# Banks released in two parts, and other orders of rounding and slab rests around TensorE's projections

### Which function is being tuned?

```python
def memory_kv(mem, g, w_k, w_v):
    mn = rmsnorm(mem, g)
    return ((mn @ w_k).reshape(B, M, X_HEADS, X_DH), (mn @ w_v).reshape(B, M, X_HEADS, X_DH))

def mixer_block(hn, ...):
    (gq, gk, gv, gr, ga, mq, mk, mv, mo, mi, mf, su, za, zb, zc) = split_in(hn @ P['w_in'][l])
    ...
    h_b, c_new, n_new, m_new = mlstm_chunked(q, k, v, log_i, log_f, ...)
    y_c, re_new, im_new = s5_ssm(su, ...)
    ...
```

### What does the change do?

- A filling group's two copies each signal, so the counts of `fl_free` double; the next group in the same banks waits for the first copy before its first two banks and for the second copy before its third bank.
- `act_project`, the plain projections, rounds the slab after the next before it copies the banks out, instead of after.
- Memory keys: the product of key slab 4 comes before the broadcast of the norm instead of after it; ScalarE rounds slab 4 before the root of the norm and slab 5 before the copy of the broadcast; VectorE takes the rests of slabs 4 and 5 earlier accordingly.
- Matrix memory: the transposes of the gate rows wait for three results of ScalarE instead of eight (the eight are waited for before the heads); one slab rest moves behind the first head's decayed keys.

```diff
@@ -262,7 +262,7 @@
             for j in range(first):
                 if j - 4 in FILL_SLAB:
                     g = FILL_SLAB.index(j - 4)
-                    sp.wait_ge(fl_free, g + 1)
+                    sp.wait_ge(fl_free, 2 * g + 2)
                     sp.dma_start(I["spill"][g], staged(g)).then_inc(fl_stored, 16)
                 slab(j)
                 sp_behind_slab(sp, j)
@@ -299,9 +299,11 @@
             nc.vector.tensor_tensor(WL[:, slot], WRAW[:, slot], WH[:, slot].bitcast(F32),
                                     ALU.subtract).then_inc(w_lo, 1)
 
-        def split_step(pe, out, slot, xh, xl, w, k, nk):
+        def split_step(pe, out, slot, xh, xl, w, k, nk, third=None):
 
             for t in range(len(out)):
+                if t == 2 and third is not None:
+                    pe.wait_ge(*third)
                 pe.matmul(out[t], WH[:, slot, w, :], xh(k, t), start=(k == 0), stop=False)
                 pe.matmul(out[t], WH[:, slot, w, :], xl(k, t), start=False, stop=False)
             for t in range(len(out)):
@@ -347,8 +349,9 @@
                     if g < 2:
                         evacuated(pe, G_SU + 3 + g)
                     else:
-                        pe.wait_ge(fl_free, g if g >= 4 else g - 1)
-                last = split_step(pe, banks(fill_bank(g)), FILL_SLAB[g] % 2, xh_cols, xl_cols, k, k, KT)
+                        pe.wait_ge(fl_free, 2 * (g if g >= 4 else g - 1) - 1)
+                third = (fl_free, 2 * (g if g >= 4 else g - 1)) if k == 0 and g >= 2 else None
+                last = split_step(pe, banks(fill_bank(g)), FILL_SLAB[g] % 2, xh_cols, xl_cols, k, k, KT, third)
                 if k == KT - 1:
                     last.then_inc(fl_ready, 1)
 
@@ -362,8 +365,7 @@
             if g:
                 act.wait_ge(fl_stored, 16 * g)
             for to, bank in zip(split3(staged(g)), acc(fill_bank(g))):
-                last = nc.scalar.activation(to, bank, ACT.Copy, scale=FILL_SCALE[g])
-            last.then_inc(fl_free, 1)
+                nc.scalar.activation(to, bank, ACT.Copy, scale=FILL_SCALE[g]).then_inc(fl_free, 1)
 
         def act_fill_hi(act, g):
 
@@ -400,10 +402,10 @@
 
             def one(n, g, slot, gslot, z, half):
                 act.wait_ge(acc_ready, g + 1)
+                act_hi(act, n + 2, slot, half, None)
                 for to, bank in zip(split3(dst[:, bass.ts(z, N)]), acc(gslot)):
                     last = nc.scalar.activation(to, bank, ACT.Copy, scale=scale)
                 last.then_inc(acc_free[gslot], 1)
-                act_hi(act, n + 2, slot, half, None)
             if count > 1:
                 with act.Fori(0, count // 2) as i:
                     for s in range(2):
@@ -587,14 +589,16 @@
             nc.scalar.activation(W(1), W(4), ACT.Exp).then_inc(s5_exp, 1)
             nc.scalar.activation(W(2), W(5), ACT.Sin).then_inc(s5_exp, 1)
             nc.scalar.activation(W(3), W(5), ACT.Sin, scale=0.5).then_inc(s5_exp, 1)
+            hi(4, 3)
             act.wait_ge(norm_pe, 1)
             nc.scalar.activation(NRM[:, 12:14], ps[:, 6, 0:2], ACT.Sqrt, bias=EPSC, scale=1.0 / D).then_inc(norm_act, 1)
-            hi(4, 3)
+            hi(5, 4)
             act.wait_ge(norm_pe, 2)
             nc.scalar.activation(RB[:, 0:MEM], ps[:, 7, 0:MEM], ACT.Copy).then_inc(norm_act, 1)
             square_x(0)
             for n in range(5, 10):
-                hi(n, n - 1)
+                if n > 5:
+                    hi(n, n - 1)
                 square_x(n - 4)
             for n in range(10, 12):
                 hi(n, None, n - 9)
@@ -660,16 +664,18 @@
             for k in range(4, KT):
                 total(k)
             lo(3)
+            lo(4)
             dve.wait_ge(norm_act, 1)
             root_inverse(12, 2)
             diagonals(12, 2).then_inc(norm_dve, 1)
-            lo(4)
+            lo(5)
             dve.wait_ge(norm_act, 2)
             for g in range(4):
                 keys_out(g)
             total_x(0)
             for n in range(5, 9):
-                lo(n)
+                if n > 5:
+                    lo(n)
                 total_x(n - 4)
                 keys_out(n - 1)
             for n in range(9, 12):
@@ -736,9 +742,10 @@
             pe.wait_ge(norm_dve, 8)
             columns(6, (0, 128))
             keys(3)
+            keys(4)
             pe.wait_ge(norm_dve, 9)
             pe.matmul(ps[:, 7, 0:MEM], ONES, SS[:, 0:MEM], start=True, stop=True).then_inc(norm_pe, 1)
-            for g in range(4, KT):
+            for g in range(5, KT):
                 keys(g)
 
             def wide(w, s, kk):
@@ -1111,7 +1118,7 @@
 
         def pe_s5(pe):
             pe_fill(pe, "w")
-            pe.wait_ge(fl_free, 3)
+            pe.wait_ge(fl_free, 6)
             for q in range(4):
                 su = SUT[:, q, 0:T].rearrange("p (n j) -> p j n", j=8)
                 for j in range(8):
@@ -1193,7 +1200,7 @@
                 pe.wait_ge(glu_lo, k + 1)
                 for m in ((1, 0) if k < 3 else (0, 1)):
                     if k == 0 and m == 1:
-                        pe.wait_ge(fl_free, 12)
+                        pe.wait_ge(fl_free, 24)
                     elif k == 0:
                         pe.wait_ge(s5_done, 4)
                     last = step(m, k)
@@ -1487,13 +1494,14 @@
             L(nc.vector.tensor_copy(EMCOL[:, :, :], ps[:, 7, 32:64].rearrange("p (c h) -> p c h", h=4)))
             nc.vector.tensor_copy(ECOL[:, :, :], ps[:, 7, 0:32].rearrange("p (c h) -> p c h", h=4)).then_inc(ml_ecol, 1)
             dve.wait_ge(ml_ecol, 1)
-            dve_project(dve, SL_MV + 3, 1)
             L(nc.vector.memset(V1[:, :, 128:129], 1.0))
             L(nc.vector.memset(CC[:, 0, :], 0.0))
             for h in range(4):
                 dve.wait_ge(ml_pe, ml_at("tr", h + 1))
                 nc.vector.tensor_tensor(KE[:, :, :], two(5), ECOL[:, :, h:h + 1].to_broadcast([128, 8, 128]),
                                         M).then_inc(ml_dve, 1)
+                if h == 0:
+                    dve_project(dve, SL_MV + 3, 1)
                 dve_fill(dve, f"m{h}a")
                 dve.wait_ge(ml_exp, NCH * (h + 1))
                 nc.vector.tensor_tensor(ST[:, :, :], c8(TMP[:, 0, 0:T]), two(5), M).then_inc(ml_dve, 1)
@@ -1555,7 +1563,7 @@
 
         def pe_mlstm(pe):
             pe_project(pe, SL_MV, G_MV, 3)
-            pe.wait_ge(ml_rows, 8)
+            pe.wait_ge(ml_rows, 3)
             for c in range(NCH):
                 pe.transpose(ps[:, 7, 4 * c:4 * c + 4], R[5][:, chunk(c)], IDENT[0:4, 0:4])
                 pe.transpose(ps[:, 7, 32 + 4 * c:36 + 4 * c], R[4][:, chunk(c)], IDENT[0:4, 0:4])
@@ -1566,6 +1574,7 @@
             pe.wait_ge(mk_in, 16)
             pe.wait_ge(mq_in, 16)
             pe.wait_ge(ml_ecol, 1)
+            pe.wait_ge(ml_rows, 8)
             for h in range(4):
                 if h:
                     pe.wait_ge(ml_on, h)
@@ -1915,7 +1924,7 @@
                 dve_fill(dve, f"g{hp}t")
 
         def pe_gla_decay(pe):
-            pe.wait_ge(fl_free, 20)
+            pe.wait_ge(fl_free, 40)
             pe.wait_ge(ml_on, 4)
             pe.wait_ge(consts_in, 32)
             for hp in range(2):
@@ -3539,7 +3548,7 @@
             pe_headnorm(pe, 1)
             pe.wait_ge(gl_oo, 4)
             pe_project(pe, SL_GR, G_GR, 1)
-            pe.wait_ge(fl_free, FILLED)
+            pe.wait_ge(fl_free, 2 * FILLED)
             pe_project(pe, SL_GR + 1, G_GR + 1, 3)
             pe_gates(pe)
             pe_out(pe)
```

### What did one profiled run look like?

The page is one execution under the profiler, slowest core; times in us unless marked ns, Lnnn a source line. Parts: engine busy times, 40 slices in busy tenths (PEclk is TensorE's granted clock), DMA queues, the critical chain, the costliest instruction groups (busy, mean ns, idle before and its releaser), DMA issues. The chain is left out here.

```text
span 2165.9 us, 35604 instructions
## 1 busy us (share of the span) xinstructions
PE 2129.4 (98%) x15116; PEld 2084.3 (96%) x15116; DVE 1247.6 (58%) x1666; ACT 752.8 (35%) x1075; POOL 294.5 (14%) x463
## 2 busy tenths in 40 slices
PE   7999999999999999999999999999999999999998
PEld 7999999999999999999999998999999999999997
DVE  6514756344456364236644232569999999864446
ACT  6313334332422222233322124344444444421113
POOL 6688920000000000000000000000000000000001
PEclk9999999999999999999999999999999999999999
DMA  7322115122422122335322144122222222353222
GB/s 276 124 70 75 60 55 189 46 95 78 150 100 79 69 91 78 118 128 183 124 84 87 41 176 173 69 81 82 74 83 78 73 83 78 104 200 125 88 68 79
DMA packets 66420, 222.81 MB, mean 103 GB/s; under 512 B 7584, under 2 KB 13136, under 8 KB 62576
## 3 DMA queue, kind: packets, MB, share of 16 engines
q1 hardware_dynamic: 46432, 130.15, 18.4%
q0 software_dynamic: 14688, 62.06, 7.7%
q10 hardware_dynamic: 5184, 28.98, 3.4%
HBM read 168.38 MB, written 51.78 MB: 102 GB/s over the span
## 5 line engine op out<-in xcount | busy, mean ns | idle before, releaser
L305 PE MATMUL ps<-XH,WH 128*128 128x352 f32 (+1 forms) x1752 | 567.7, 325 | 4.4 <-ACT STAGE L365 3.1
L306 PE MATMUL ps<-XL,WH 128*128 128x352 f32 (+1 forms) x1560 | 493.0, 321 | 0.0
L308 PE MATMUL ps<-XH,WL 128*128 128x352 f32 (+1 forms) x1752 | 371.9, 320 | 0.0
L305 PEld LDWEIGHTS ps<-XH,WH 128*128 128x128 f32 x1752 | 330.9, 189 | 13.0 <-issue 8.7
L299 DVE TENSOR_TENSOR WL<-WRAW,WH 128x1024 fp32r<-128x1024 f32 x133 | 170.5, 1282 | 270.0 <-ACT WH L294 268.5
L306 PEld LDWEIGHTS ps<-XL,WH 128*128 128x128 f32 x1560 | 295.2, 189 | 0.1
L308 PEld LDWEIGHTS ps<-XH,WL 128*128 128x128 f32 x1752 | 293.5, 189 | 0.0
L294 ACT ACTIVATE WH<-WRAW 128x1024 fp32r<-128x1024 f32 x133 | 140.8, 1059 | 326.1 <-PE ps L308 304.8
L305 PE MATMUL ps<-HX,WH 128*128 128x352 f32 (+1 forms) x480 | 152.5, 319 | 0.0
L306 PE MATMUL ps<-HX,WH 128*128 128x352 f32 (+1 forms) x480 | 150.8, 320 | 0.0
L2791 PE MATMUL ps<-B,WQ 128*128 128x258 f32 x528 | 138.2, 283 | 0.6 <-DVE WQ L3211 0.6
(11 more groups left out here) (624 smaller groups left out, 4639.5 us busy)
## 6 DMA issues: line engine op xcount, KB each, us to landing
WRAW<-in_wslabs SPq DMA_DIRECT2D x133, 512.0 KB, 3.7
WRAW<-in_wup SPq DMA_DIRECT2D x88, 256.0 KB, 2.7
scratch_spill<-STAGE SPq DMA_DIRECT2D x40, 516.0 KB, 2.7
ZS<-scratch_spill POOLq DMA_DIRECT2D x24, 516.0 KB, 5.4
scratch_h<-HOUT ACTq DMA_DIRECT2D x22, 516.0 KB, 3.1
HRAW<-scratch_h POOLq DMA_DIRECT2D x22, 516.0 KB, 5.9
XIN<-in_xT SPq DMA_DIRECT2D x8, 516.0 KB, 4.6
XR<-in_xT ACTq DMA_DIRECT2D x2, 2064.0 KB, 8.1
```

The costliest lines, as they stand in the source:

```text
L305: pe.matmul(out[t], WH[:, slot, w, :], xh(k, t), start=(k == 0), stop=False)
L306: pe.matmul(out[t], WH[:, slot, w, :], xl(k, t), start=False, stop=False)
L308: last = pe.matmul(out[t], WL[:, slot, w, :], xh(k, t), start=False, stop=(k == nk - 1))
```

### How fast was the old version?

| | us |
|---|---|
| time, median of 3 runs (lowest to highest) | 2165.12 (2164.45 to 2166.11) |
| time of the profiled execution | 2167.96 |
| its span | 2165.9 |
| TensorE matmul busy | 2129.4 (98%) |
| TensorE weight load busy | 2084.3 (96%) |
| VectorE busy | 1247.6 (58%) |
| ScalarE busy | 752.8 (35%) |
| GpSimd busy | 294.5 (14%) |

### Did it help?

About level: a run takes 0.19% more time than it did.

The changed kernel takes 2168.19 us (median of 20 runs, 2167.02 to 2171.12), the kernel before 2164.86 us (20 runs beside them, 2162.72 to 2167.76). The ratio is 1.0019, with a 95% interval from 1.0013 to 1.0025: slower by 3.3 us. The profiled executions have spans of 2167.9 and 2165.9 us. TensorE's busy time hardly moved (2128.3 us after, 2129.4 before). The traced execution of the kernel before (2167.96 us) was slower than all 20 that were timed here, so the traces are compared stage by stage and not by their spans.

A forecast was written before the change was run, and what follows sets the result against it. TensorE was taken to bound the kernel, busy for 2129.4 of 2165.9 us, so only its waits could be won. Terms of -2.0, -0.7, -1.4 and +1.8 us summed to -2.3 us: 2162.8 us, range 2159.8 to 2166.0.

The forecast's parts named there:

- the sum: Whole kernel: the four terms for fill groups, plain projections, matrix memory and memory keys add to -2.3 us, giving 2162.8 us.
- Filling groups: Fill groups: five waits for a bank's evacuation, 3.1 us, now wait for the two-bank copy only: -2.0 us.
- Plain projections: Slab waits beyond the first slab's, 2.2 us with 0.78 a memory key's; rounding first hides about half the rest: -0.7 us.
- Memory keys: Slab 4's 0.78 us wait ends, but copy and squares ahead of slab 6's rounding make key 6 late: +1.8 us.
- Matrix memory: Matrix memory: waits of 0.9 and 0.7 us end; the later evacuation may give back 0.2: -1.4 us.
- The strongest way to the slower side: Late squares push the norm of x and slabs behind by 4 us; copies' second part is waited for anyway: 2166.5 us.

### Why was the prediction wrong?

The main cause: TensorE now reaches the last of four tables that GpSimd makes for the S5 branch (`XP`) before it is ready, waits 4.37 us for it, and in and behind that wait its clock is at half, which costs another 4.28 us. With the one reciprocal that starts GpSimd's chain taken 15 us earlier in the changed kernel, and nothing else altered, wait and half clock were gone and the time fell from 2168.19 to 2159.28 us.

The forecast was 2162.8 us; the step that failed is the sum. It added the savings in front of the table (2.0 us at the filling groups, 0.7 us at the plain projections) to those behind it, as if all of them reached the end. The waits of the kernel before already listed 0.4 us for that table (TensorE's line 1125 waiting for GpSimd's line 969): GpSimd's chain was ready at the moment TensorE needed it, with nothing to spare, so no microsecond won ahead of it could pass. The wait grew by 4.0 us (0.36 to 4.37 us): counted from TensorE's first product of a projection of x, TensorE came to the table 3.3 us earlier and GpSimd had it ready 0.7 us later. The sum gave no price to the wait that then opens, nor to the clock behind it.

- Filling groups, -2.0 us: the mechanism was right. The waits for the stage's copies fell by 1.7 us (4.2 to 2.5 us). With the old single signal put back in the changed kernel the wait for the table was 2.7 us instead of 4.4, and the next stage started at 330.1 us in both: the saving was real and was wholly lost.
- Plain projections, -0.7 us: right in kind. From its first product of a projection of x to its coming to the table TensorE took 217.1 us after (68.29 to 285.37) and 220.4 us before (66.43 to 286.81), 3.3 us less; with the single signal put back it took 219.25 us, so about 2.2 us of this are the filling groups' and 1.1 us the projections'. Their one wait for a slab rest, 0.8 us, is gone. The 1.4 us of waits that the forecast halved held 0.44 us of a memory key as well.
- Memory keys, +1.8 us: the waits came at the keys for which they were forecast (1.32 us at key 5, 1.71 us at key 6), but the second by another path. The forecast put two squares ahead of ScalarE's rounding of slab 6; this rounding came only 0.30 us later (28.79 against 28.49 us). It is VectorE's rest of slab 6 that came 1.76 us later (31.35 against 29.59 us), since VectorE now waits for slab 5 before it copies out the finished keys. That key 6 is nearly as late as forecast (32.70 against 31.05 us) is luck. Nor is it shown that the delay lasts: the reciprocal behind it ran 1.8 us later (79.91 against 78.11 us), but with the old order put back in the changed kernel it ran at 79.98 us. The new order alone in the kernel before took 2165.80 us against 2165.54 us (ratio 1.0007, 0.9998 to 1.0016). The keys are not the main cause, for with their old order the changed kernel still waited 5.1 us at the table, at half clock behind it, and took 2166.51 us (ratio 1.0007), no faster than the kernel before. Nor do they open the wait: in all five traces in which the reciprocal is not taken early it ran 11.6 to 11.7 us behind TensorE's first product of a projection of x, so late keys shift GpSimd's chain and TensorE alike. Three comparisons put their cost at 0.07, 0.10 and 0.12% (1.5 to 2.6 us); none of them alone settles it.
- Matrix memory, -1.4 us: the mechanism was right, and a second gain was left out. The stretch from the gated linear unit to the first head's products that wait for VectorE is 2.98 us shorter (88.08 to 85.10 us). The waits of 0.87 and 0.75 us went and one of 0.38 us came. The rest is the clock, which in the kernel before dipped behind the first of these waits. Windows behind the transposes of the gate rows (start:end, us, TensorE busy, number, granted clock, DMA share, GB/s), first of the kernel before, where they end at 384.9 us:

```profile
384.00:388.00 4.00, 4.00 (x27) 0.70 0.09 17
```

  then of the kernel before with the new key order alone, which has the same wait (0.86 us) and no dip:

```profile
384.00:388.00 4.00, 4.00 (x31) 1.00 0.20 36
```

  and after, where they end at 388.8 us:

```profile
388.00:392.00 4.00, 4.00 (x33) 1.00 0.30 72
```

  Without the dip the old stretch took 86.58 us (324.88 to 411.46). So without the dip the change wins 1.5 us here, close to the forecast, and the dip is worth another 1.5 us in the traces that have it, two of three with the old order of waits.
- The strongest way to the slower side was named as late squares that delay the norm of x by 4 us. The late side came, but by another way.

Where the table does not hold TensorE, the savings do add up. With the reciprocal early in both kernels the change is worth 6.3 us (2165.56 to 2159.28 us), and the two traces account for it: TensorE comes to the table 2.8 us earlier (285.21 against 288.00 us), is 0.3 us quicker from there to the gated linear unit (36.13 against 36.47 us) and 3.0 us quicker from there to the first head's products (85.09 against 88.05 us). That is 6.1 us, the difference of their spans (2157.5 against 2163.6 us). The forecast of 2.3 us had charged 1.8 us for the keys and left out the 1.5 us of the dip. The wait and the half clock take back 8.9 us.

GpSimd's chain also got longer by itself: from the reciprocal's end to the end of the fourth table it took 209.4 us after (80.26 to 289.69) and 208.7 us before (78.46 to 287.12). Operations of one shape differ in length, as three lines of GpSimd's timeline after show:

```profile
219.66 1.04 POOL L937 TENSOR_TENSOR SCR<-RS,WP 128x512 f32<-128x512 f32 x1
...
223.28 1.91 POOL L937 TENSOR_TENSOR SCR<-RS,WP 128x512 f32<-128x512 f32 x1
...
286.49 3.20 POOL L976 TENSOR_TENSOR XP<-XP,SCR 128x1024 f32<-128x1024 f32 x1
```

The first two are the same product of 128 x 512 values, 1.04 us and 1.91 us; the third ends the fourth table, and took 3.20 us where the kernel before needed 2.39 us. Beside the first two VectorE ran these:

```profile
220.10 2.48 DVE L1053 TENSOR_TENSOR T<-ps,RS 64x1024 f32<-64x1024 f32 x2
222.62 1.67 DVE L1073 SCALAR_TENSOR_TENSOR T<-T,SC 128x1024 f32<-128x1024 f32 x1
```

The quick one overlaps products that read one operand from PSUM (`ps`), the slow one a step with both operands in SBUF. The Trainium skill, in "GPSIMD Engine Reference", section "Specifications", says that GpSimd's ports to SBUF are shared with VectorE and contend with some of its instructions, among them those with two SBUF inputs; the spread of 1.04 to 1.91 us for one shape agrees, though no run here took VectorE's work away to show it.

### What carries over to other kernels?

Before adding up savings on the busiest engine, look for the next place where it waits for a chain on another engine, however short that wait is: 0.4 us of wait means no slack, and every saving ahead of it will turn into waiting there. When such a chain is found, free it first (here one small operation moved 15 us earlier), then the savings show: the same change went from 3.3 us slower to 6.3 us faster. And a wait on TensorE costs more than its length when the clock falls in it, so a saving that lengthens one wait can lose more than it won.

### What was not expected of the hardware?

The granted clock of TensorE fell to half (0.50, 1.2 GHz of 2.4 GHz) in or soon after waits of 5.1, 4.4 and 2.7 us for the table, and came back only after several microseconds of work, at about 299 us in the changed kernel, 9 us after the wait's end. It cost 4.28 us there, as much as the wait of 4.37 us. The Trainium skill, in "TensorE: Matmul & The Clock Gate", section "HAM oscillation — how this bites in real kernels", describes waits that throw the clock back; this trace agrees (1.00 before the wait, 0.50 behind it).

The fall does not go by the length of the wait alone: behind a wait of 0.36 us at the same table, the clock dipped to 0.75 in the profiled execution of the kernel before and stayed at 1.00 with the new key order alone. Behind the table stand 16 narrow products in both. In the matrix memory stand 24 products of 4 columns behind a wait of 0.87 us: there the clock fell to 0.70 in the kernel before and to 0.59 in the kernel before with the early reciprocal, and stayed at 1.00 with the new key order alone. In the five traces of kernels without that wait the same narrow products ran and the clock stayed at 1.00.
